# The causal mask of diagonal score blocks moved into spare rows of the low-key product

**Trace summary.** One profiled execution on the slowest core, in us unless ns is written; L12 is line 12 of the kernel. 1 busy time (PEld: TensorE's weight loads), 2 busy tenths in 40 slices (PEclk: granted clock), 3 DMA queues, 4 the chain that ended last, 5 costly groups with the idle time before them and its releaser, 6 DMA issues. The chain is left out here.

```text
span 1900.9 us, 25021 instructions
## 1 busy us (share of the span) xinstructions
PE 1881.7 (99%) x8955; PEld 1534.4 (81%) x8955; DVE 1261.8 (66%) x2132; ACT 859.6 (45%) x1530; POOL 444.2 (23%) x358
## 2 busy tenths in 40 slices
PE   8999999999999999999999999999999999999999
PEld 7997666667888888888888888887888888888887
DVE  7867888988533664444257779868656665668964
ACT  5545688885433333333312414454433444344442
POOL 1001001011222332222000100004435343515620
PEclk9999999999999999999999999999999999999999
DMA  6200000022333334444355345132323232366342
GB/s 175 57 1 1 1 2 2 1 45 67 100 113 115 102 87 144 142 134 137 132 182 177 122 158 190 63 94 83 112 89 124 93 111 89 106 236 228 106 143 84
DMA packets 226010, 197.21 MB, mean 104 GB/s; under 512 B 54540, under 2 KB 180702, under 8 KB 225887
## 3 DMA queue, kind: packets, MB, share of 16 engines
q1 hardware_dynamic: 225887, 195.62, 33.6%
HBM read 143.83 MB, written 51.64 MB: 103 GB/s over the span
## 5 line engine op out<-in xcount | busy, mean ns | idle before, releaser
L2164 DVE TENSOR_TENSOR pair_l<-raw,pair_h 128x512 fp32r<-128x512 f32 x80 | 69.4, 869 | 133.7 <-ACT pair_h L1495 133.7
L3003 PE MATMUL bank<-d_h,pair_h 128*128 128x512 f32 x384 | 149.4, 389 | 0.0
L3004 PE MATMUL bank<-d_l,pair_h 128*128 128x512 f32 x384 | 149.4, 389 | 0.0
L3005 PE MATMUL bank<-d_h,pair_l 128*128 128x512 f32 x384 | 149.4, 389 | 0.0
L3003 PE MATMUL bank<-actT_h,pair_h 128*128 128x512 f32 x352 | 137.2, 390 | 0.0
L3005 PE MATMUL bank<-actT_h,pair_l 128*128 128x512 f32 x352 | 137.0, 389 | 0.0
L3004 PE MATMUL bank<-actT_l,pair_h 128*128 128x512 f32 x352 | 137.0, 389 | 0.0
L3003 PE MATMUL bank<-actT_h,block_h 128*128 128x512 f32 x336 | 131.2, 390 | 0.2 <-DVE block_l L2164 0.2
L3005 PE MATMUL bank<-actT_h,block_l 128*128 128x512 f32 x336 | 130.8, 389 | 0.0
L3004 PE MATMUL bank<-actT_l,block_h 128*128 128x512 f32 x336 | 130.7, 389 | 0.0
L3003 PE MATMUL bank<-t_h,block_h 128*128 128x512 f32 x320 | 124.9, 390 | 0.8 <-DVE block_l L2164 0.7
(11 more groups left out here) (454 smaller groups left out, 5070.3 us busy)
## 6 DMA issues: line engine op xcount, KB each, us to landing
raw<-in_w_in SPq DMA_DIRECT2D x60, 512.0 KB, 4.8
raw<-in_w_up SPq DMA_DIRECT2D x44, 512.0 KB, 5.2
gates_kept<-kept SPq DMA_DIRECT2D x40, 512.0 KB, 2.7
left_raw<-spilled SPq DMA_DIRECT2D x77, 256.0 KB, 2.8
sig_all<-gates_kept SPq DMA_DIRECT2D x24, 512.0 KB, 4.3
spilled<-spill_s SPq DMA_DIRECT2D x44, 256.0 KB, 2.0
raw<-in_w_branch SPq DMA_DIRECT2D x16, 512.0 KB, 5.7
block<-in_w_down SPq DMA_DIRECT2D x6, 1024.0 KB, 7.6
```

Of the source, the lines that this page charges most:

```text
L2164: nc.vector.tensor_tensor(operand_l(n), pair_source(n), operand_h(n).bitcast(F32), ALU.subtract).then_inc(pair_low, 1)
L3003: nc.tensor.matmul(out, wh, b[0][:, kt, :], start=start and kt == 0, stop=False, skip_group_check=seeded)
L3004: nc.tensor.matmul(out, wh, b[1][:, kt, :], start=False, stop=False, skip_group_check=seeded)
L3005: ins = nc.tensor.matmul(out, wl, b[0][:, kt, :], start=False, stop=stop and kt == 3, skip_group_check=seeded)
```

**Old kernel.**

- median of 3 runs: 1903.71 us (1902.44 to 1908.25)
- the profiled execution: 1902.66 us, span 1900.9 us, mean granted PE clock 0.999
- PE busy: 1881.7 us, 99% of the span
- DVE, ACT, POOL busy: 66%, 45%, 23%
- attention: from about 165 to 437 us of the span

**Reference program.**

```
ss_ = einsum('bqgrd,bqgkd->bqgrk', qb, ksel) * scale          # slc: all earlier keys
ps  = softmax(where(kpos <= t, ss_, NEG));   o_s = ps @ vsel
wmask = (kp <= t) & (kp > t - WIN) & (kp >= 0)                 # win
pw  = softmax(where(wmask, sw, NEG));        o_w = pw @ vwb
pc  = softmax(where(c_end <= t, sc, NEG));   o_c = pc @ vc     # cmp
o = g0 * o_c + g1 * o_s + g2 * o_w
```

**Modification.** The 61 unread rows of the low-key product become a mask. POOL builds `key_steps` (128 keys by 61 rows) and `query_steps` (61 rows by 128 queries) from powers of two: rows that carry three keys each for the first 15 keys, and two keys each for the others. A key after the query gets a large negative sum, a key at or before it gets zero. DVE copies `key_steps` beside the keys' rests for the first two tiles, and SP copies `query_steps` once into each of the three `q_row` tiles, with three DMAs of 61 rows, in slot 0.

A task in `spare_masked` then reads all 128 rows in its diagonal unit and leaves out the bf16 mask product. All three maxima rows of the query tile are inside those 128 rows, so such a unit first waits until the maxima rows of the later kinds have landed too. The set holds the `slc` and `win` tasks whose diagonal unit comes at least `SPARE_LEAD = 4` slots after the slot in which the tile's `cmp` row is queued: 26 of 32. The tasks 0, 1, 24, 30, 33 and 36 keep the triangular product.

```diff
+    landing_slot = {n: slot["n"] for slot in slots for n in slot["rows"]}
+    spare_masked = {n for n in range(2, NT) if n % 3 < 2 and last_unit[n] - landing_slot[n // 3 * 3 + 2] >= SPARE_LEAD}
...
+                if slot["n"] == 0:
+                    sp.wait_ge(consts_made, STEPS_FROM + 13)
+                    for i in range(ROWS):
+                        sp.dma_start(q_row[i][HD + SPARE:P, :, :].bitcast(F32),
+                                     query_steps[SPARE:HD, :].unsqueeze(1).broadcast_to([HD - SPARE, REP, P])).then_inc(
+                                         steps_placed, 16)
...
+            nc.gpsimd.memset(key_steps[:, :], 0.0).then_inc(consts_made, 1)
+            pool.wait_ge(consts_made, STEPS_FROM + 1)
+            key_step(0, TRIPLES, 1, 3, TRIPLE_KEY[0])
+            key_step(TRIPLES, TRIPLES + PAIR_ROWS, FIRST_PAIR, 2, PAIR_KEY[0])
...
+            place_added(0)
+            nc.gpsimd.memset(query_steps[:, :], 0.0).then_inc(consts_made, 1)
...
                 if T < 2:
+                    dve.wait_ge(consts_made, STEPS_FROM + 6)
                     for ty in range(2):
-                        for d0, d1 in ((0, ty), (ty, ty + 1), (ty + 1, HD)):
+                        for d0, d1 in ((0, ty), (ty, ty + 1), (ty + 1, SPARE)):
...
+                    nc.vector.tensor_copy(kd[:, :, 1, 1, SPARE:HD],
+                                          key_steps[:, :].unsqueeze(1).broadcast_to([P, 2, HD - SPARE]))
...
-                    mask = tri[:, :] if j == blocks - 1 else None
+                    closing = j == blocks - 1
+                    if closing and n in spare_masked:
+                        pe.wait_ge(steps_placed, PLACED_FROM + 16 * ROWS)
+                        for landed, base in row_landed[n % 3 + 1:]:
+                            pe.wait_ge(landed, base + ROW_LOADS * (n // 3 + 1))
+                    mask = tri[:, :] if closing and n not in spare_masked else None
...
-                used = HD + n % 3 + 1
+                used = P if n in spare_masked and j == blocks - 1 else HD + n % 3 + 1
```

More of the change, by code:

```diff
@@ L73 @@
 KB = 1024
+STEPS_FROM = 14
 DIFFS = 16
@@ L225 @@
 ROWS = 3
+SPARE = 3
+TRIPLES = 5
+PAIR_ROWS = HD - SPARE - TRIPLES
+FIRST_PAIR = 1 + 3 * TRIPLES
+SPARE_LEAD = 4
+PAIR_KEY, PAIR_QUERY = (1.0, 2.0 ** 70), (2.0 ** 40, 2.0 ** -30)
+TRIPLE_KEY, TRIPLE_QUERY = (1.0, 2.0 ** 50, 2.0 ** 100), (2.0 ** 24, 2.0 ** -26, 2.0 ** -76)
 ROW_LOADS = 16 * REP
@@ L459, in build @@
         wtmp = small("wtmp", [P, REP])
+        key_steps = small("key_steps", [P, HD - SPARE])
+        query_steps = small("query_steps", [HD, P])
         kcAB = [place(f"kcAB{g}", at, [P, 2, P], F32R) for g, at in enumerate((195.25, 198))]
@@ L544, in build @@
         norm_spread = sem("norm_spread")
+        steps_placed, PLACED_FROM = w1_loaded, 16 * 4
         row_landed = ((norm_spread, 4), (xh_first, TT), (xl_first, TT))
@@ L617, in build @@
         W2_LOADS = 16
-        pool_loaded = ((pool_ends, 16), (w1_loaded, 80), (const_loaded, 192), (pool_ends, 32))
+        pool_loaded = ((pool_ends, 16), (w1_loaded, PLACED_FROM + 16 * ROWS + 16), (const_loaded, 192), (pool_ends, 32))
         combine_loaded, combine_stored, block21_loaded = wo_loaded
@@ L1217, in _, with key_step, query_step @@
                                         ALU.subtract).then_inc(wpl_pool, 1)
-            for T in range(LAST):
+            def key_step(b0, b1, k0, stride, value):
+                part = key_steps[:, b0:b1]
+                nc.gpsimd.affine_select(out=part, in_=part, compare_op=ALU.not_equal, fill=value, base=-k0,
+                                        pattern=[[-stride, b1 - b0]], channel_multiplier=1).then_inc(consts_made, 1)
+            def query_step(rows, compare, offset, stride, value):
+                part = query_steps[0:rows, :]
+                nc.gpsimd.affine_select(out=part, in_=part, compare_op=compare, fill=-value, base=offset,
+                                        pattern=[[1, P]], channel_multiplier=-stride).then_inc(consts_made, 1)
+            nc.gpsimd.memset(key_steps[:, :], 0.0).then_inc(consts_made, 1)
+            pool.wait_ge(consts_made, STEPS_FROM + 1)
+            key_step(0, TRIPLES, 1, 3, TRIPLE_KEY[0])
+            key_step(TRIPLES, TRIPLES + PAIR_ROWS, FIRST_PAIR, 2, PAIR_KEY[0])
+            pool.wait_ge(consts_made, STEPS_FROM + 3)
+            key_step(0, TRIPLES, 2, 3, TRIPLE_KEY[1])
+            key_step(TRIPLES, TRIPLES + PAIR_ROWS, FIRST_PAIR + 1, 2, PAIR_KEY[1])
+            pool.wait_ge(consts_made, STEPS_FROM + 5)
+            key_step(0, TRIPLES, 3, 3, TRIPLE_KEY[2])
+            place_added(0)
+            nc.gpsimd.memset(query_steps[:, :], 0.0).then_inc(consts_made, 1)
+            pool.wait_ge(consts_made, STEPS_FROM + 7)
+            query_step(HD, ALU.is_ge, 0, 2, PAIR_QUERY[0])
+            pool.wait_ge(consts_made, STEPS_FROM + 8)
+            query_step(HD, ALU.not_equal, 0, 2, PAIR_QUERY[1])
+            pool.wait_ge(consts_made, STEPS_FROM + 9)
+            nc.gpsimd.memset(query_steps[0:SPARE + TRIPLES, :], 0.0).then_inc(consts_made, 1)
+            pool.wait_ge(consts_made, STEPS_FROM + 10)
+            query_step(SPARE + TRIPLES, ALU.is_ge, 8, 3, TRIPLE_QUERY[0])
+            pool.wait_ge(consts_made, STEPS_FROM + 11)
+            query_step(SPARE + TRIPLES, ALU.not_equal, 8, 3, TRIPLE_QUERY[1])
+            pool.wait_ge(consts_made, STEPS_FROM + 12)
+            query_step(SPARE + TRIPLES, ALU.not_equal, 7, 3, TRIPLE_QUERY[2])
+            for T in range(1, LAST):
                 place_added(T)
```

**Outcome.** The edit hardly moved the run time (+0.21%).

The changed kernel is slower by a fifth of a per cent: 1907.74 us against 1903.93 us for the kernel before, medians of 22 runs each. The ratio is 1.0021, with a 95% interval from 1.0015 to 1.0027, or +2.9 to +5.1 us. The profiled execution took 1907.31 us, its span is 1905.6 us and its mean granted clock 0.997.

A forecast was written before the change was run, and what follows sets the result against it. The prediction took PE, busy 99% of the span, to bound the kernel. Its terms, -6.0 + 1.0 + 6.0 + 1.6 = +2.6 us, led to a forecast of 1906.0 us, with a range of 1898.0 to 1910.0.

The forecast's parts named there:

- 26 triangles, 0.23 us each: In attention's diagonal units, 26 of 32 triangle products leave PE at 0.23 us each, saving 6.0 us.
- 1.0 us lost on the way: In attention, four or five triangle savings near PE's waits or a busy ACT turn into waiting: some 1.0 us.
- 128 rows at no price: In unmasked diagonal units, the low product reading 128 rows in place of 65 or 66 costs 0.
- POOL, DVE, SP hidden: New work off PE costs nothing; uncovered, POOL's would be about 7 us and DVE's copies 0.6 us.
- the sign that was set: Ahead of attention, DVE's offsets and PE's projection should not move.
- The wait of task 42, 6.0 us: At unit 127, PE waits 6.0 us for task 44's `cmp` row, queued behind four weight loads, without shrinking.
- The clock, 1.6 us: Behind the gap at unit 127, the granted clock falls to 0.50 and costs 1.6 us, ends 0 and 3.0.
- Task 39's half microsecond: At unit 114, the `cmp` row lands at 381.6 and the unit starts at 382.07: half a microsecond in hand.
- The step DMAs on one engine: Rival, start of attention: three step DMAs on one engine delay maxima rows; at twice the mean time, 1918 us. Chance 0.03.
- One sign: Attention up to unit 127 less than 3.5 us earlier would mean ACT and DVE's pace was taken too lightly.
- the saving arrives whole: Rival: no stall at unit 127, task 44's `cmp` row landing 6 us sooner; 1897.7 to 1898.7 us. Chance 0.13.

The follow-up runs named there:

- The variant: The changed kernel with the next stage's first weight loads one slot later in SP's queue, behind task 44's maxima rows: 1899.71 us, ratio 0.9976 to the kernel before.
- the wait alone: The kernel before with all its triangles, but unit 127 waits for the maxima rows of tasks 43 and 44: 1911.60 us, ratio 1.0037.
- PE kept busy: The changed kernel with unit 127's first product issued 20 times more ahead of its wait: 1905.09 us, ratio 1.0005 to the kernel before.
- both masks: The variant with all 32 triangles put back beside the mask in the spare rows: 1903.68 us, ratio 0.9999 to the kernel before.
- steps spread: The variant with each DMA of 61 step rows cut into two, of 13 and 48 rows: 1899.34 us, ratio 0.9974 to the kernel before.
- a lead of three: The variant with SPARE_LEAD 3 in place of 4, so tasks 24, 30, 33 and 36 lose their triangles too: 1903.42 us, ratio 1.0000 to the kernel before.

**Why the prediction was right.**

It named the place, the cause and the sign: +2.3 us by the median against +3.8 measured, inside the range. Step by step:

- **26 triangles, 0.23 us each.** Right in number and price: six are left, and an unmasked unit needs 0.53 us (431.82 to 432.35) where 0.46 to 0.55 was said.
- **1.0 us lost on the way.** Nearly right: five savings of 26 are lost, 1.2 us. The first two triangles, units 20 and 25, give nothing at all: the table has no gain from unit 7 to 32. Two more vanish between the units 78 and 87, and the last, unit 146, gives nothing either. PE's waits for DVE's maxima grew behind the units 20 and 80 (0.49 us at 215.92, where it was 0.25 before, and 0.18 at 325.14, where none stood), and behind unit 146 PE waits 0.17 us for ACT; for the units 25 and 78 no wait is named. The place at 215.92 was not among the three of the prediction. The variant lost 1.6 (4.4 of 6.0 arrive), but 0.35 of that falls between the units 7 and 13, where no triangle is left out.
- **128 rows at no price.** Right, by the rows of unit 141.
- **POOL, DVE, SP hidden.** Wrong for DVE by half a microsecond, near the 0.6 that was named for copies that are not covered. DVE's idle 1.02 us was taken as their cover; but it lies ahead of the chain, where DVE waits for ACT, and the copy lies behind that wait, where all that follows it is later. So PE's projection did move, against the sign that was set. Half of the 0.5 is seen to come from the copies, the rest is without a named cause. POOL is hidden: its six first instructions ran from 21.1 to 22.7 us, and the offset at 31.02. SP held up its own maxima rows, as the last point tells, and nobody waited.
- **The wait of task 42, 6.0 us.** Right in place and cause, and 5.7 to 6.2 in size in three traces (the change, the wait alone, PE kept busy). It does not shrink as PE gets earlier: SP's weights started 3.1 us earlier too, as was argued.
- **The clock, 1.6 us.** Too small: 2.5 to 2.7. The step took the first gap of attention as its measure, after which 3.4 us ran at the lower clock; behind the longer gap it was 5.9 us of work. The upper end, 3.0, had it. The measure was loose in itself too: in three traces (both masks, steps spread, a lead of three) the clock stayed at 1.00 at the start of attention, and unit 7 came only 0.4 us sooner after unit 0, since PE then waited 0.45 us for DVE.
- **Task 39's half microsecond.** It held; neither the change nor the variant has a wait there.
- **The step DMAs on one engine.** By the rule that was quoted from the Trainium skill (DMA: Bandwidth & Descriptors, "Why a DMA increments its semaphore by 16 and not by 1") they run on a single engine, and the trace agrees (6.7% of 16 engines, below). The prediction's sum says 19.6 us and an end at 190.0; the first maxima row behind them was issued at 182.9 and landed after 7.3 us, at 190.3. SP was held up too, so the last row of task 2 landed at 194.5 and not at about 192; unit 13 came at 198.9, and 4.4 us were left of the 5.7.

One sign pointed elsewhere: unit 126 is 3.1 us earlier than before, and under 3.5 was to mean that the pace of ACT and DVE was taken too lightly. From unit 7 it is 4.0; the difference is what stands ahead of attention.

With the terms as the changed kernel's trace has them, the sum is -6.0 + 1.3 + 5.7 + 2.7 + 0.5 = +4.2 us in place of +2.6. The two terms that were too small are the low clock (1.6) and the new work (0). The range was 12 us wide, so that the time fell into it says little; that the wait stood where it was said to stand, and for that reason, says more.

The rival "the saving arrives whole" is near what the kernel becomes when one entry of a queue is moved: 4.4 of the 6.0 us arrive.

**What to carry to other kernels.**

When work is removed and a wait put in its place, list each wait with the time at which its last event lands in the old trace, not with its distance in slots: 25 waits were free and the 26th cost more than all 26 savings. A small transfer that nobody waited for may stand behind a large one in the same queue, and it must be moved before anyone is made to wait for it. A stall of the engine that bounds the kernel can cost more than its length: behind 5.5 us of idle the clock fell and cost 2.5 us more, behind 1.4 us it held. And an engine's idle time covers new work only if it lies behind that work: DVE's idle time ahead of the copies covered nothing.

**What the runs showed of the hardware.**

Behind the idle 5.54 us the granted clock was 0.50 from 405.60 to 412.43, 6.83 us where the stretch of the earlier trace rows was 3.40, and it began a microsecond before work returned; with 1.40 us of idle in the same place, behind 4.8 us of products, it did not fall. At the start of attention PE idled 2.1 to 2.5 us in all nine traces, and the clock fell in six of them and held in three. A DMA of 61 partitions occupied one engine and held up its issuer. The changed kernel's trace, 173 to 180 us, where nothing else moves (packets, MB, share of 16 engines):

```profile
q1 hardware_dynamic: 257, 0.13, 6.7%
```

6.7% of 16 engines is about one engine, busy all the time. SP needed 4.4 and 5.8 us to issue two of the three, where a maxima row takes 0.6:

```profile
L955 SPq DMA_DIRECT2D q_row<-query_steps x3: 802/4442/5761, 171.7 to 177.0; - x3
```
